# Whole 128-column weight tiles in the 64-row expert passes, and an earlier fetch for the first expert

## The diff under test

Passes whose width is in `WHOLE` (64 alone) take the branch with one 128-column weight tile for each product. And the first expert's gate and up chunks 4 to 7 are fetched right behind chunks 0 to 3, without the wait for the gathered rows.

```diff
+WHOLE = (64,)
 TURNED = (112, 120, 128, 108) + tuple(w for w in WIDTHS if w > P)
...
             e0 = sp.value_load(first[0:1, 0:1], min_val=0, max_val=E - 1)
-            for f in range(4):
+            for f in range(FT):
                 gu_chunk(e0, f)
...
             sp.wait_ge(S("rows0_ld"), 64)
-            for f in range(4, FT):
-                gu_chunk(e0, f)
             sp.wait_ge(S("id_mm"), 1)
...
                         for k in range(KT):
-                            if w > P:
+                            if w > P or w in WHOLE:
                                 ins = m.matmul(ps[:, f % 2, g_ * W:g_ * W + w], wg[:, f, k, g_, :], xT[:, k, 0:w], start=(k == 0), stop=(k == KT - 1))
                             else:
                                 for c in (0, 64):
```

## The program it belongs to

```python
def clamped_swiglu(gu):
    gate = jnp.minimum(gu[:, :D_FF], 7.0)
    up = jnp.clip(gu[:, D_FF:], -7.0, 7.0)
    return gate * jax.nn.sigmoid(1.702 * gate) * (up + 1.0)

# for every expert e, over the rows (tokens) that the router sent to it; D = D_FF = 1024
act = clamped_swiglu(xb @ w_gu[e] + b_gu[e])     # w_gu[e]: 1024 x 2048
y = act @ w_dn[e] + b_dn[e]                      # w_dn[e]: 1024 x 1024
```

## Where the time went without the edit

| what | value |
|---|---|
| time, median of 3 runs | 2148.88 us (2148.15 to 2153.59) |
| span of the profiled execution | 2150.9 us |
| TensorE matmul busy | 2107.4 us, 98% |
| TensorE weight load busy | 1751.3 us, 81% |
| VectorE busy | 1014.2 us, 47% |
| ScalarE busy | 369.9 us, 17% |
| GpSimd busy | 601.2 us, 28% |
| mean DMA rate | 246 GB/s |
| chain that ended last: TensorE's share | 91% |
| of it L1981 (gate and up, 64-column tiles) | 23% |
| of it L1978 (gate and up, 128-column tiles) | 20% |
| of it L1996 (down) | 19% |

### Its profile

The page is one execution under the profiler, slowest core; times in us unless marked ns, Lnnn a source line. Parts: engine busy times, 40 slices in busy tenths (PEclk is TensorE's granted clock), DMA queues, the critical chain, the costliest instruction groups (busy, mean ns, idle before and its releaser), DMA issues.

```text
span 2150.9 us, 56778 instructions
## 1 busy us (share of the span) xinstructions
PE 2107.4 (98%) x23498; PEld 1751.3 (81%) x23498; DVE 1014.2 (47%) x2158; ACT 369.9 (17%) x768; POOL 601.2 (28%) x905
## 2 busy tenths in 40 slices
PE   9999999999899999999999999899999999999998
PEld 7545566544488999999999999899999999999443
DVE  4665467534854545454444442442223333343474
ACT  3120166501411101010000000010000000000444
POOL 0456578300133131313122121142112222222420
PEclk9999999999899999999999999999999999999999
DMA  5100011512299999999999995797667888885741
GB/s 212 45 27 6 6 60 39 193 57 71 103 380 416 418 416 419 416 377 376 345 350 352 337 330 208 282 407 269 232 232 253 300 315 302 306 316 199 253 157 40
DMA packets 101821, 528.25 MB, mean 246 GB/s; under 512 B 22328, under 2 KB 26216, under 8 KB 49616
## 3 DMA queue, kind: packets, MB, share of 16 engines
q1 hardware_dynamic: 76896, 465.58, 57.3%
q0 software_dynamic: 24816, 61.12, 8.2%
HBM read 496.06 MB, written 27.30 MB: 243 GB/s over the span
## 4 chain that ended last, share of the span: by engine, by line
PE 91%; DVE 3%; issue 2%; ACT 2%; DMA 1%; POOL 1%; POOLq 0%; DVEq 0%; SPq 0%; ACTq 0%
PE ps L1981 23%; PE ps L1978 20%; PE ps L1996 19%; PE ps L1704 5%; PE ps L2056 3%; PE ps L2009 3%; PE ps L1809 3%; PE ps L1693 3%; PE ps L1816 2%; PE ps L1723 1%; PE ps L1757 1%; PE ps L1655 1%; PE ps L1789 1%; PE ps L1688 1%; PE ps L1741 1%
## 5 line engine op out<-in xcount | busy, mean ns | idle before, releaser
L1981 PE MATMUL ps<-xT,wg 128*64 128x108 f32 (+5 forms) x10752 | 505.2, 257 | 9.9 <-issue 6.5
L1981 PEld LDWEIGHTS ps<-xT,wg 128*64 128x64 f32 x10752 | 501.6, 138 | 13.7 <-issue 13.7
L1978 PE MATMUL ps<-xT,wg 128*128 128x144 f32 (+5 forms) x3072 | 429.7, 303 | 0.0
L1978 PEld LDWEIGHTS ps<-xT,wg 128*128 128x128 f32 x3072 | 426.6, 190 | 2.1 <-issue 0.6
L1996 PE MATMUL ps<-actT,wd 128*64 128x108 f32 (+9 forms) x5376 | 410.6, 274 | 0.0
L1996 PEld LDWEIGHTS ps<-actT,wd 128*64 128x64 f32 (+1 forms) x5376 | 406.4, 152 | 1.0 <-issue 0.2
L1510 DVE TENSOR_SCALAR gb<-ps,bcur 128x256 f32<-128x256 f32 x264 | 127.8, 484 | 470.2 <-PE ps L1978 244.7
L922 ACT ACTIVATE sg<-gb 128x256 f32<-128x256 f32 x264 | 110.0, 417 | 1211.2 <-DVE gb L1510 1211.2
L639 POOL DMA_INDIRECT xg<-normalised_rows,rowc x184 | 178.5, 970 | 74.0 <-issue 45.7
L669 POOL COPY rowc<-rowq 128x8 uint32 (+1 forms) x34 | 6.5, 192 | 584.0 <-DVE xT L1475 581.6
L1523 DVE STREAM_TRANSPOSE yb<-ps 128x1024 f32<-128x1024 f32 x27 | 33.7, 1250 | 288.1 <-PE ps L1996 288.1
(11 more groups left out here) (416 smaller groups left out, 2005.9 us busy)
## 6 DMA issues: line engine op xcount, KB each, us to landing
wg<-in_w_gu SPq DMA_DIRECT2D x264, 1024.0 KB, 7.4
wd<-in_w_dn SPq DMA_DIRECT2D x132, 1024.0 KB, 8.0
expert_rows<-yb POOLq DMA_DIRECT2D x60, 128.0 KB, 6.0
expert_rows<-yb POOLq DMA_DIRECT2D x28, 160.0 KB, 5.3
hT<-in_x_cm SPq DMA_DIRECT2D x8, 512.0 KB, 8.6
cumb<-gate_sums SPq DMA_DIRECT2D x4, 1024.0 KB, 4.6
x<-in_x_tm SPq DMA_DIRECT2D x1, 4096.0 KB, 13.9
wout<-in_w_out SPq DMA_DIRECT2D x1, 4096.0 KB, 21.1
```

Source lines behind the costliest of these rows:

```text
L1978: ins = m.matmul(ps[:, f % 2, g_ * W:g_ * W + w], wg[:, f, k, g_, :], xT[:, k, 0:w], start=(k == 0), stop=(k == KT - 1))
L1981: ins = m.matmul(ps[c:c + 64, f % 2, g_ * W:g_ * W + w], wg[:, f, k, g_, c:c + 64], xT[:, k, 0:w], start=(k == 0), stop=(k == KT - 1))
```

## Measured

The kernel now needs 0.92% more time.

The changed kernel takes 2170.43 us (median of 4 runs, 2168.81 to 2171.41) beside 2149.8 us of the kernel before (4 runs, 2148.15 to 2153.59): a ratio of 1.0092, 95% interval 1.008 to 1.0104. It is slower, by about 20.6 us; the two profiled executions differ by 18.9 us (2150.9 and 2169.8 us).

A forecast was written before the change was run, and what follows sets the result against it. The prediction took TensorE to bound the kernel where the change acts: 2148.9 + 13.3 (second 64-row pass) + 4.9 (first) - 0.5 (earlier fetch) = 2166.6 us, 8 times in 10 between 2150 and 2171.

The forecast's parts named there:

- TensorE bounds the kernel here: Where the change acts, TensorE is busy 98% of the span and next weights arrive before it asks around both 64-row passes.
- The floor for 128-column loads: Gate and up of both 64-row passes: loads follow 111 ns apart, 64 rows cannot hide them, 28.4 us a pass.
- +13.3 us for the second pass: Gate and up of the second 64-row pass: 256 records at 111 ns take 28.4 us, against 15.15 us before.
- The first pass was forecast to lose less: Gate and up of the first 64-row pass: +4.9 us, since slower records give the code time to arrive.
- 6.0 us of gaps: First 64-row pass, 1370.07 to 1393.54: gaps no data explains, taken for code fetched on the loop's first turn.
- let the down part stay: Down part of the 64-row passes: its time was taken as unchanged.
- booked at -0.5 us: First expert's earlier gate and up chunks: they can remove at most the 0.5 us gap in its pass, no collision expected.
- The time forecast, 2166 us: Whole kernel: 2166 us, 8 times in 10 between 2150 and 2171; slower 0.76, faster 0.15, within 0.3% 0.09.

## Afterwards

### Why the prediction was right

The main cause of the outcome: in the gate and up products of the two passes with 64 rows, whole tiles of 128 float32 columns follow one another at 112.3 ns, the floor of their loads, while the two 64-column tiles that they replaced took 2 x 29.6 = 59.2 ns, because the two halves of the array load and stream side by side. 256 records at 112.3 ns make 28.7 us where an undisturbed pass had 15.1 us. (A record is one of the two matmul records of a float32 product in the trace.)

Point by point:

- That TensorE bounds the kernel here, so that its own time counts in full, held. The two passes together grew from 53.56 to 71.44 us, +17.88 of the 18.9 us between the profiled spans, and after the change TensorE had no gap in them.
- The floor for 128-column loads, taken as 111 ns from eight loads behind one another elsewhere in the kernel and from two that no stream held up, measured 112.3 ns. With whole tiles at all widths up to 128 rows it stood at 112.3 to 114.2 ns, whatever the rows. The forecast of +13.3 us for the second pass came out as +13.65 us.
- What ties it to the loaded columns is the run with 64-column tiles, all of one half first and then the other: the same rows and mostly the same PSUM elements from record to record, half the columns, and 58 ns within a half in place of 112.3. Half the columns are also half the results to write; but twice the rows, 128 in place of 64, are twice the results, and left whole tiles at 112.7 ns. A wait between additions to the same elements is not the cause: those 58 ns lie between such additions, and alternating gate and up products, so that whole products behind one another add to different elements, left both passes at 28.69 and 28.80 us.
- The first pass was forecast to lose less, as its 6.0 us of gaps before were taken for code that came late. +4.9 us were expected, and +5.23 us in gate and up measured. The gaps were not weights: the last of the pass's eight gate and up chunks was issued at 1345.3 us, the slowest landed 7.6 us after its issue, and the pass began at 1370.07. The trace ties them to the code. In the kernel before, 16 KB packets of the instruction queue landed at 1375.65, 1381.49 and 1388.29 us, and the three gaps ended 1.2 to 1.6 us later, at 1377.10, 1382.73 and 1389.86; in the second pass, without gaps, no such packet came. From gap to gap are 127 and 128 records: at 29.6 ns they take 3.8 us, and the packets came 5.8 and 6.8 us apart. With the halves one after the other, which is the same number of instructions and the same weights, 128 records take 6.1 us, and no gap was left. No run changed the amount of code alone, so this rests on the times in the traces.
- For the first pass's excess of 8.3 us over the second the prediction named only the 6.0 us of gaps, and it let the down part stay. It left out the clock: after the third gap the last 64 gate and up records stood 56 ns apart at a granted clock of 0.50 (1.2 GHz), some 1.7 us more than at 29.6 ns, and the down part that followed took 8.04 us. After the change the clock stayed at 1.00 (2.4 GHz) and the down part took 7.04 us, 1.00 us less, which was not forecast.
- One step missed: the earlier fetch of the first expert's gate and up weights was booked at -0.5 us, for a gap in that expert's pass. Fetched early, the eight chunks were issued by 567.3 us and had landed 19.9 us later at most, before the pass began at 593.63, and still there were gaps of 0.24 and 0.60 us in gate and up and 0.61 us in the down part. With the early fetch alone the kernel took 2151.17 us beside 2149.64 (ratio 1.0005, interval 0.9995 to 1.0014). That gap was not a wait for weights: in both kernels a gap stands after 438 records, while the program waits for weights and for PSUM only where a chunk begins, every 64 records. Before the change that gap ended 1.4 us after a packet of the instruction queue had landed, and after the change the three gaps ended 1.3 to 1.5 us after one. With whole tiles at every width up to 128, thus fewer and slower instructions, this pass had none.
- The time forecast, 2166 us, is 4.4 us under the measured 2170.43, which lies just inside the upper end of the stated range, 2171. The profiled stretches give +18.9 us, the medians +20.6 us; the interval of the ratio, 17 to 22 us, holds both.

The Trainium skill, page "TensorE: Matmul & The Clock Gate", section "LDWEIGHTS (loading the stationary operand)", prices a load by its columns alone, at P / 1.2 ns, an estimate of 106.7 ns for 128 columns; the measured floor of 112.3 ns agrees within 6%. The Trainium skill, page "TensorEngine Tiling (Array Packing)", section "Key Properties", says that different tiles can load weights and multiply in parallel; the 29.6 ns of the halves in turn, against 58 ns within one half, agrees.

### What to carry to other kernels

Fewer, larger matmuls are not cheaper by themselves: for float32 weights of 128 columns reckon with the longer of the stream and about 112 ns, here the crossing is between 128 and 136 moving rows. Below it (64 to 128 rows were measured), cut the weights into column halves and issue them in turn, half by half, so that both halves of the array work at once; the order matters, since the same tiles one half after the other took 24.5 us where in turn they took 15.1. Such a floor can be read before anything is run, from groups in the trace whose streams are too short to set the distance of their loads.

### What the runs showed of the hardware that was not expected

The first turn of a loop body can stall a quick TensorE without any data being late: 6.0 us of gaps in 23.4 us of the first 64-row pass, none in the second. The packets of the instruction queue give it away: in the first pass one landed every 5.8 to 6.8 us, for each 128 records or so, and each gap ended 1.2 to 1.6 us after one. The gaps vanished in the kernels whose records came more slowly, at 112.3 ns with half the instructions and at 47.9 ns on average with all of them.

The gaps cost more than their own length. The granted clock of that pass's gate and up was 0.90, with 0.50 over its last 64 records, after the longest gap, and 1.00 after the change, when the engine was busy throughout. With the early fetch alone, which kept the gaps, it fell as well, to 0.59 over the last 64 records; with the halves one after the other, without gaps, it stayed at 1.00.

Tiles of one column half that follow each other came every 58 to 59 ns, and near each change of halves three pairs of records started 3 to 6 ns apart without being issued in turn, which makes the average of 47.9 ns.
